# Attention probabilities and the first layer norm's rows turned on VectorE and carried through DRAM, HGRN pairs in 12 slots

## The chip, the cores and the metric

The program runs on one core of one Trainium2 chip. The core has four compute engines here: TensorE (PE, matrix products; PEld is its loading of weights), VectorE (DVE), ScalarE (ACT) and GpSimd (POOL). Each has its own queue and works it in order; semaphores tie the queues together. SyncE (SP) computes nothing: its queue issues nearly all DMA transfers, and a wait in it holds back every transfer behind it. The metric is the device time of one execution in microseconds.

## The reference

One layer of a bidirectional encoder over 256 tokens of width 2048, all in float32. Cut to what this change touches:

```python
h = _layernorm(x, ln_emb_g, ln_emb_b)              # the first layer norm
proj = h @ w_in[l]                                 # c_q, c_kv, f_fw, f_bw, q, i, k_rope, q_mem, g, gates
y_hg  = _hgrn2_branch(...)                         # gated linear recurrence, 8 heads, both directions
y_mla = _mla_branch(...)                           # 8 heads of latent attention
y_mem = _memory_branch(q_mem, mem, mem_w_kv[l])    # 4 heads of attention to 256 memory tokens
merged = sum over b of sigmoid(gate_b) * (y_b @ w_branch_b)
h = _layernorm(ALPHA * h + merged @ w_o[l], ln1_g[l], ln1_b[l])
ff = (jax.nn.silu(h @ w_ffn_gate[l]) * (h @ w_ffn_up[l])) @ w_ffn_down[l]
h = _layernorm(ALPHA * h + ff, ln2_g[l], ln2_b[l])

# inside both attentions, per head:
s = einsum('bqhd,bkhd->bhqk', q, k) * scale
p = softmax(s, axis=-1)
o = einsum('bhqk,bkhd->bqhd', p, v)
```

The output has to agree with this reference within float32 rounding, so every large product is made of three with operands split into a high part (fp32r) and a low remainder.

## The kernel before

The weights arrive as a stream of pieces of 128 x 2048 numbers (1 MB). Every piece n has the same life: SP loads it into one of four buffers `raw` as soon as TensorE has used up piece n - 4 (`load`, L556), ScalarE rounds it to the high part (`split_hi`, L936), VectorE subtracts to the low part (`split_lo`, L1343), TensorE multiplies. The pieces come in phases: mem_k (0 to 7), mem_v (8 to 15), c_q (16 to 19), c_kv (20 to 23), f_fw, f_bw, q_hg, i_hg (24 to 55), uq, uk, uv, k_rope (56 to 63), q_mem (64 to 71), g_hg (72 to 79), gates (80 to 127), branch, w_o, ffn, down.

Up to the piece of branch the order is written as slots. In slot n ScalarE and VectorE split piece n + 2 and then do whatever else the tables give to this slot (`slot`, L1023 and L1568); TensorE, behind piece n, does what `after(n)` (L2241) gives it; SP has other transfers between its loads. Slot n of VectorE may so run beside TensorE's piece n or, where VectorE is behind, n + 1.

**The first layer norm.** The tokens' rows (`h_tok`) are normalised on VectorE in slots 8 to 11, in each slot two blocks of 512 columns of one tile of 128 tokens. The projections need them turned, features on partitions. For this TensorE transposes blocks of 128 x 128 against the identity: behind each of the pieces 11 to 14, two groups of four (`turn`, L2142) into a PSUM bank `side`; ScalarE rounds the bank to `act_hi` (`turned_part`, L998), VectorE subtracts to `act_lo` (`lo_of_turned`, L1388). The first product of c_q waits until all eight groups are split.

**Attention.** Unit u (8 heads of MLA, then 4 of memory) has its scores behind piece s (s from `ATTN_SLOTS`): row maximum on VectorE in slot s + 1, exponential on ScalarE in slot s + 1, normalisation on VectorE in slot s + 2, four transposes of the probabilities on TensorE behind piece s + 2 (L2203), copy of the result by ScalarE in slot s + 3, product with the values behind piece s + 3 (L2210, L2216), split of the result in slot s + 4. The MLA units start at pieces 68, 72, ..., 96, the memory units every third slot after HGRN.

**HGRN.** Four pairs of heads, 13 slots each from slot 49 on; step 10 and step 12 of a pair do nothing. Four slots after step 11 VectorE takes a reciprocal and the gain (`hg_norm`, L1515).

**Turning through DRAM.** Other tensors are already turned without TensorE: VectorE transposes within 32 x 32 squares (`squares`, L1396), SP saves the squares to a DRAM scratch and fetches them back in another order, four fetches of 128 KB, one for each quarter of the partitions (`save`, `fetch`, L608 to L616). So it goes with c_q, c_kv, the forget gates, q_mem, g_hg, the merged branches and the feed-forward columns.

## Time and profile before

| | us |
|---|---|
| median of 3 runs (lowest, highest) | 1716.46 (1715.71, 1716.59) |
| the profiled execution | 1715.36 |
| its span, first to last instruction | 1713.6 |
| TensorE busy in it | 1706.1 |
| VectorE busy | 1157.7 |
| ScalarE busy | 812.5 |
| GpSimd busy | 94.7 |

The span is the time between the first and the last instruction of the profiled execution, so the execution itself is 1.8 us longer. Busy time is the time in which an engine has an instruction under way. TensorE's mean granted clock is 1.00, which is 2.4 GHz.

### The profile page before, as it was taken

The page shows a single profiled execution, that of the slowest core. Times are in us where ns is not written, and L with a number is a line of the kernel's source. Part 1 is how long each engine was busy: PE and PEld are TensorE (multiplying, and loading weights), DVE is VectorE, ACT ScalarE, POOL GpSimd, SP SyncE. Part 2 cuts the span into 40 slices and gives each one's busy share as a digit, 9 for nine tenths or more (in the row PEclk, how much of TensorE's full clock was granted, in tenths as well). Part 3 has the DMA queues.
Part 4 walks back from the last instruction along what each step waited for, and adds up shares of the span by engine and source line. Part 5 has one row for each costly group of instructions (what it writes and reads, how often), then busy time and mean ns, then how long its engine had stood idle before and what let it go on. Part 6 is the DMA issues. An engine that isn't in the chain of part 4 may idle for free.

```text
span 1713.6 us, 20425 instructions
## 1 busy us (share of the span) xinstructions
PE 1706.1 (100%) x8742; PEld 1416.2 (83%) x8742; DVE 1157.7 (68%) x996; ACT 812.5 (47%) x669; POOL 94.7 (6%) x87
## 2 busy tenths in 40 slices
PE   9999999999999999999999999999999999999999
PEld 8888888888878788888888888888888888888886
DVE  4764556677675746444666679888879798655445
ACT  4454555455444535444444526554555545443332
POOL 0000002213021300000000000000000000000000
PEclk9999999999999999999999999999999999999999
DMA  9666875555455567646888958778787876878553
GB/s 364 239 248 214 257 236 202 173 187 171 163 177 178 173 197 260 243 172 221 270 268 261 381 172 266 240 248 251 231 260 238 245 243 164 267 244 307 196 197 123
DMA packets 140250, 391.69 MB, mean 229 GB/s; under 512 B 9088, under 2 KB 60672, under 8 KB 125696
## 3 DMA queue, kind: packets, MB, share of 16 engines
q1 hardware_dynamic: 132448, 370.86, 64.5%
q0 software_dynamic: 2720, 10.49, 3.4%
q10 hardware_dynamic: 4992, 9.05, 1.4%
q8 instruction: 69, 1.13, 0.3%
q14 instruction: 21, 0.17, 0.0%
HBM read 361.91 MB, written 27.79 MB: 227 GB/s over the span
## 4 chain that ended last, share of the span: by engine, by line
PE 98%; DVE 1%; DMA 0%; issue 0%; ACT 0%; POOL 0%; DVEq 0%; POOLq 0%
PE pair L2089 21%; PE pair L2091 21%; PE pair L2090 21%; PE pair L2363 4%; PE pair L2364 4%; PE pair L2365 4%; PE pair L2063 3%; PE side L2343 3%; PE side L2344 3%; PE side L2345 3%; PE pair L2061 1%; PE pair L2343 1%; PE pair L2345 1%; PE pair L2344 1%; PE pair L2073 1%; PE side L2171 1%
## 5 line engine op out<-in xcount | busy, mean ns | idle before, releaser
L1348 DVE TENSOR_TENSOR weight_lo<-raw,weight_hi 128x2048 fp32r<-128x2048 f32 x210 | 482.1, 2298 | 417.8 <-ACT weight_hi L940 416.4
L940 ACT ACTIVATE weight_hi<-raw 128x2048 fp32r<-128x2048 f32 x210 | 402.4, 1916 | 535.5 <-DMA raw<-in_stream 535.2
L2089 PE MATMUL pair<-weight_hi,act_both 128*128 128x512 f32 x928 | 369.3, 398 | 0.6 <-DVE weight_lo L1348 0.6
L2091 PE MATMUL pair<-weight_hi,act_both 128*128 128x512 f32 x928 | 361.7, 390 | 0.0
L2090 PE MATMUL pair<-weight_lo,act_both 128*128 128x512 f32 x928 | 361.4, 389 | 0.0
L2089 PEld LDWEIGHTS pair<-weight_hi,act_both 128*128 128x128 f32 x928 | 174.2, 188 | 36.9 <-issue 1.3
L2091 PEld LDWEIGHTS pair<-weight_hi,act_both 128*128 128x128 f32 x928 | 174.2, 188 | 36.6
L2090 PEld LDWEIGHTS pair<-weight_lo,act_both 128*128 128x128 f32 x928 | 174.4, 188 | 35.6 <-issue 0.2
L1247 ACT ACTIVATE part_hi<-part_raw 128x2048 fp32r<-128x2048 f32 x60 | 113.8, 1912 | 117.0 <-DVE part_raw L1831 48.5
L1811 DVE TENSOR_TENSOR part_lo<-part_raw,part_hi 128x2048 fp32r<-128x2048 f32 x60 | 136.6, 2283 | 38.6 <-ACT part_hi L1247 38.6
L2089 PE MATMUL pair<-weight_hi,ff_both 128*128 128x512 f32 x352 | 136.9, 389 | 0.0
L2090 PE MATMUL pair<-weight_lo,ff_both 128*128 128x512 f32 x352 | 136.9, 389 | 0.0
L2091 PE MATMUL pair<-weight_hi,ff_both 128*128 128x512 f32 x352 | 136.9, 389 | 0.0
L2363 PE MATMUL pair<-weight_hi,act_both 128*128 128x512 f32 x320 | 124.5, 389 | 0.0
L2364 PE MATMUL pair<-weight_lo,act_both 128*128 128x512 f32 x320 | 124.5, 389 | 0.0
L2365 PE MATMUL pair<-weight_hi,act_both 128*128 128x512 f32 x320 | 124.5, 389 | 0.0
L1818 DVE TENSOR_TENSOR weight_lo<-raw,weight_hi 128x2048 fp32r<-128x2048 f32 x40 | 91.4, 2285 | 0.0
L1253 ACT ACTIVATE weight_hi<-raw 128x2048 fp32r<-128x2048 f32 x40 | 76.1, 1903 | 5.4 <-DMA raw<-in_stream 5.4
L2090 PEld LDWEIGHTS pair<-weight_lo,ff_both 128*128 128x128 f32 x352 | 66.1, 188 | 13.8
L2089 PEld LDWEIGHTS pair<-weight_hi,ff_both 128*128 128x128 f32 x352 | 66.1, 188 | 13.8
L2091 PEld LDWEIGHTS pair<-weight_hi,ff_both 128*128 128x128 f32 x352 | 66.1, 188 | 13.5
L2365 PEld LDWEIGHTS pair<-weight_hi,act_both 128*128 128x128 f32 x320 | 60.1, 188 | 12.6
(316 smaller groups left out, 2545.1 us busy)
## 6 DMA issues: line engine op xcount, KB each, us to landing
raw<-in_stream SPq DMA_DIRECT2D x256, 1024.0 KB, 5.4
part_raw<-in_stream SPq DMA_DIRECT2D x30, 1024.0 KB, 7.0
part_raw<-in_stream POOLq DMA_DIRECT2D x10, 1024.0 KB, 10.3
scratch<-spill ACTq DMA_DIRECT2D x32, 256.0 KB, 5.1
ln_rows<-in_ln_rows SPq DMA_DIRECT2D x6, 1024.0 KB, 8.0
gate<-scratch SPq DMA_DIRECT2D x12, 512.0 KB, 6.7
ff_scratch<-ff_blocks SPq DMA_DIRECT2D x11, 512.0 KB, 5.3
ff_land<-ff_scratch SPq DMA_DIRECT2D x44, 128.0 KB, 5.3
```

The costliest lines, as they stand in the source:

```text
L940: act.activation(hi_of(n), raw_of(n), ACT.Copy).then_inc(extra_h if extra(n) else h_ready, 1)
L1247: act.activation(part_hi[:, k % 3, :], part_of(WEIGHT[j]), ACT.Copy).then_inc(part_h, 1)
L1253: act.activation(weight_hi[:, plain_slot(m), :], raw[:, plain_slot(m), :], ACT.Copy).then_inc(plain_h, 1)
L1348: dve.tensor_tensor(lo_of(n), raw_of(n), hi_of(n).bitcast(F32), ALU.subtract)\
L1811: dve.tensor_tensor(part_lo_of(w), part_of(w), part_hi[:, (PRODUCTS * p + j) % 3, :].bitcast(F32), ALU.subtract).then_inc(part_l, 1)
L1818: dve.tensor_tensor(weight_lo[:, plain_slot(m), :], raw[:, plain_slot(m), :], weight_hi[:, plain_slot(m), :].bitcast(F32), ALU.subtract).t ...
L2089: pe.matmul(out, hi[:, k0 + k, tok], w_hi[:, k, :], start=first and k == 0, stop=False)
L2090: pe.matmul(out, hi[:, k0 + k, tok], w_lo[:, k, :], start=False, stop=False)
L2091: mm = pe.matmul(out, lo[:, k0 + k, tok], w_hi[:, k, :], start=False, stop=last and k == 3)
L2363: pe.matmul(out, act_hi[:, a, tok], w_hi[:, k], start=q == 0 and k == 0, stop=False)
L2364: pe.matmul(out, act_hi[:, a, tok], w_lo[:, k], start=False, stop=False)
L2365: mm = pe.matmul(out, act_lo[:, a, tok], w_hi[:, k], start=False, stop=q == 3 and k == 3)
```

## The change

The eight groups of TensorE transposes of the first layer norm and the four transposes of each of the twelve attention units are taken out. In their place VectorE transposes 32 x 32 squares, SP saves these to DRAM and fetches them back turned, and ScalarE and VectorE split (or copy) from the landed buffer in SBUF instead of from PSUM.

For the layer norm this goes by four blocks of 512 columns: block c is transposed in VectorE's slot `LN_BLOCKED[c]` and split in the slot `LN_SPLIT[c]`; the four pieces of c_q wait for one block each. For attention, unit u is saved by SP behind load s + 6, fetched behind load s + 7, copied by ScalarE in slot s + 6, multiplied behind piece s + 6, and its result is split in slot s + 7. A pair of HGRN takes 12 slots. The blocks of q_mem and g_hg have one buffer instead of two. The twenty filler matmuls at the start write all four `side` banks. The identity counts on a semaphore shared with other constants.

```diff
-LN_SLOT = 11
-HG_SLOT, HG_STEPS, PAIRS = FIRST["i_hg"] + 1, 13, 4
+LN_BLOCKED = (11, 12, 12, 13)
+LN_SPLIT = (15, 16, 16, 17)
+HG_SLOT, HG_STEPS, PAIRS = FIRST["i_hg"] + 1, 12, 4
...
+            def carry_prob(n):
+                u = unit_at(n, 6)
+                if u is not None:
+                    sp.wait_ge(p_blocked, u + 1)
+                    sp.dma_start(prob_scratch[u].rearrange("m p e -> p m e"),
+                                 prob_blocks[:].rearrange("p (m e) -> p m e", e=2 * SQ)).then_inc(p_out, 16)
+                u = unit_at(n, 7)
+                if u is not None:
+                    sp.wait_ge(p_out, 16 * (u + 1))
+                    if u:
+                        sp.wait_ge(pt_done, u)
+                    for m in range(QUADS):
+                        src = prob_scratch[u, TT * m:TT * m + TT].rearrange("t (i a) e -> a (t i) e", i=QUADS)
+                        sp.dma_start(prob_land[SQ * m:SQ * m + SQ].rearrange("p (s e) -> p s e", e=2 * SQ), src)\
+                            .then_inc(p_in, 16)
...
+            def save_ln(c):
+                sp.wait_ge(rows_blocked, c + 1)
+                sp.dma_start(ln_scratch[c].rearrange("m p e -> p m e"), ln_blocks[c][:]).then_inc(ln_out[c % 2], 16)
+            def fetch_ln(c):
+                sp.wait_ge(ln_out[c % 2], 16 * (c // 2 + 1))
+                for m in range(QUADS):
+                    src = ln_scratch[c, TT * m:TT * m + TT].rearrange("t (i a) e -> a (t i) e", i=QUADS)
+                    sp.dma_start(ln_land[SQ * m:SQ * m + SQ, c].rearrange("p (s e) -> p s e", e=P), src)\
+                        .then_inc(land_in[c], 16)
...
# ScalarE, slot
+                for c in range(4):
+                    if n == LN_SPLIT[c]:
+                        act.wait_ge(land_in[c], 16 * QUADS)
+                        act.activation(squared(act_hi[:, 4 * c:4 * c + 4, :]), slices(ln_land[:, c]), ACT.Copy)\
+                           .then_inc(turned_h, 1)
-                if LN_SLOT < n <= LN_SLOT + 4:
-                    for b in (2 * (n - 1 - LN_SLOT), 2 * (n - 1 - LN_SLOT) + 1):
-                        turned_part(b, 0)
...
-                u = unit_at(n, 3)
+                u = unit_at(n, 6)
                 if u is not None:
-                    act.wait_ge(p_turned, u + 1)
+                    act.wait_ge(p_in, 16 * QUADS * (u + 1))
...
# VectorE, attention and slot
-                    last.then_inc(p_done, 1)
+                    chain(last)
+                    if u:
+                        dve.wait_ge(p_out, 16 * u)
+                    for t in range(TT):
+                        dst = prob_blocks[:].rearrange("p (m t k b) -> p t k m b", m=QUADS, t=TT, k=2)[:, t]
+                        last = dve.transpose(dst, prob[:, t, :].rearrange("p (k m b) -> p k m b", k=2, m=QUADS))
+                    last.then_inc(p_blocked, 1)
...
+                for c in range(4):
+                    if n == LN_BLOCKED[c]:
+                        dve.wait_ge(h_done, 4 + c + 1)
+                        for t in range(TT):
+                            squares(ln_blocks[c][:], t, h_tok[:, t, c * 512:(c + 1) * 512], rows_blocked)
+                    if n == LN_SPLIT[c]:
+                        dve.wait_ge(turned_h, c + 1)
+                        part = (slice(None), slice(4 * c, 4 * c + 4))
+                        dve.tensor_tensor(squared(act_lo[part]), slices(ln_land[:, c]),
+                                          squared(act_hi[part].bitcast(F32)), ALU.subtract).then_inc(turned_l, 1)
...
# TensorE
-                u = unit_at(n, 2)
+                u = unit_at(n, 6)
                 if u is not None:
-                    pe.wait_ge(p_done, u + 1)
+                    pe.wait_ge(pt_done, u + 1)
                     if u >= 1:
                         pe.wait_ge(y_l, u)
-                    for k in range(2):
-                        for t in range(TT):
-                            at_ = k * T + t * P
-                            mm = pe.transpose(side[3][:, at_:at_ + P], prob[:, t, k * P:(k + 1) * P], ident[:])
-                    mm.then_inc(p_turned, 1)
...
-                if LN_SLOT <= n < LN_SLOT + 4:
-                    for b in (2 * (n - LN_SLOT), 2 * (n - LN_SLOT) + 1):
-                        turn(b, h_tok, 0, h_done)
...
-            pe.wait_ge(turned_l, 8)
-            t_phase("c_q", 4, 4, act_hi, act_lo)
+            pe.wait_ge(const_in, 16 * 8)
+            for j in range(4):
+                n = FIRST["c_q"] + j
+                pe.wait_ge(turned_l, j + 1)
+                t_piece(Nth(n), GROUP["c_q"], j, 4, act_hi, act_lo)
+                after(n)
```

How the queues stand, at the three places where the path through DRAM enters. First SP's queue from the load of piece 12 on, before; `raw` is the buffer of the pieces (those of 128x2x1024 are c_q and later), `h_scratch` keeps the normalised rows for the residual:

```order
L568 DMA raw<-in_stream 128x2048 x4
L568 DMA raw<-in_stream 128x2x1024 x4
L631 DMA h_scratch<-h_tok 128x2048 x2
L568 DMA raw<-in_stream 128x2x1024 x8
L610 DMA turned_scratch<-c_blocks 128x8x128
```

And now, from the first save of the layer norm on; the `ln_blocks` are the four column blocks, the loads between are pieces 16, 17, 18 and 19:

```order
L656 DMA ln_scratch<-ln_blocks_116 128x8x128
L575 DMA raw<-in_stream 128x2x1024
L656 DMA ln_scratch<-ln_blocks_117 128x8x128
L663 DMA ln_land<-ln_scratch 32x8x128 x4
L656 DMA ln_scratch<-ln_blocks_118 128x8x128
L575 DMA raw<-in_stream 128x2x1024
L663 DMA ln_land<-ln_scratch 32x8x128 x4
L656 DMA ln_scratch<-ln_blocks_119 128x8x128
L663 DMA ln_land<-ln_scratch 32x8x128 x4
L575 DMA raw<-in_stream 128x2x1024
L663 DMA ln_land<-ln_scratch 32x8x128 x4
L575 DMA raw<-in_stream 128x2x1024
```

Between the loads of pieces 15 and 19 stand 20 more transfers, each save behind a wait for VectorE and each fetch behind a wait for its save.

Second VectorE's queue from the end of the norms on, before: the split of piece 14 and then, alternately, two subtractions of turned blocks out of PSUM and the split of the next piece; the last row opens the lower bounds of slot 16:

```order
L1385 SCALAR_TENSOR_TENSOR h_tok<-h_tok,small,ln_rows 128x512
L1348 TENSOR_TENSOR weight_lo<-raw,weight_hi 128x2048
L1391 TENSOR_TENSOR act_both<-side,act_both 128x4x128 x2
L1348 TENSOR_TENSOR weight_lo<-raw,weight_hi 128x2048
L1391 TENSOR_TENSOR act_both<-side,act_both 128x4x128 x2
L1348 TENSOR_TENSOR weight_lo<-raw,weight_hi 128x2048
L1391 TENSOR_TENSOR act_both<-side,act_both 128x4x128 x2
L1348 TENSOR_TENSOR weight_lo<-raw,weight_hi 128x2048
L1391 TENSOR_TENSOR act_both<-side,act_both 128x4x128 x2
L1348 TENSOR_TENSOR weight_lo<-raw,weight_hi 128x2048
L1407 TENSOR_TENSOR small<-small 128x16
```

And now, from the same place to the same place:

```order
L1440 SCALAR_TENSOR_TENSOR h_tok<-h_tok,small,ln_rows 128x512
L1454 STREAM_TRANSPOSE ln_blocks_116<-h_tok 128x4x4x32 x2
L1403 TENSOR_TENSOR weight_lo<-raw,weight_hi 128x2048
L1454 STREAM_TRANSPOSE ln_blocks_117<-h_tok 128x4x4x32 x2
L1454 STREAM_TRANSPOSE ln_blocks_118<-h_tok 128x4x4x32 x2
L1403 TENSOR_TENSOR weight_lo<-raw,weight_hi 128x2048
L1454 STREAM_TRANSPOSE ln_blocks_119<-h_tok 128x4x4x32 x2
L1403 TENSOR_TENSOR weight_lo<-raw,weight_hi 128x2048 x2
L1663 TENSOR_TENSOR act_both<-ln_land,act_both 128x4x256
L1403 TENSOR_TENSOR weight_lo<-raw,weight_hi 128x2048
L1663 TENSOR_TENSOR act_both<-ln_land,act_both 128x4x256 x2
L1462 TENSOR_TENSOR small<-small 128x16
```

The transposes stand ahead of the splits of pieces 14, 15 and 16, and the subtraction of block 0 stands behind the split of piece 17, those of blocks 1 and 2 behind that of piece 18.

Third VectorE's queue at the normalisation of an early attention unit, before; `att` and `side` belong to HGRN:

```order
L1348 TENSOR_TENSOR weight_lo<-raw,weight_hi 128x2048
L1504 COPY_PREDICATED att<-masks,side 128x512
L1535 RECIPROCAL small<-small 128x2
L1537 TENSOR_SCALAR prob<-prob,small 128x256 x2
L1348 TENSOR_TENSOR weight_lo<-raw,weight_hi 128x2048
```

And now:

```order
L1403 TENSOR_TENSOR weight_lo<-raw,weight_hi 128x2048
L1559 COPY_PREDICATED att<-masks,side 128x512
L1590 RECIPROCAL small<-small 128x2
L1592 TENSOR_SCALAR prob<-prob,small 128x256 x2
L1598 STREAM_TRANSPOSE prob_blocks<-prob 128x2x4x32 x2
L1403 TENSOR_TENSOR weight_lo<-raw,weight_hi 128x2048
```

Two transposes of 128 x 256 stand behind each unit's normalisation, ahead of the next split.

## Rows read from the trace of the kernel before

**Rows 1.** The head of the page: span, then busy time of each engine.

```profile
span 1713.6 us, 20425 instructions
...
PE 1706.1 (100%) x8742; PEld 1416.2 (83%) x8742; DVE 1157.7 (68%) x996; ACT 812.5 (47%) x669; POOL 94.7 (6%) x87
```

**Rows 2.** Waits of PE: line, whom it waited for, us, times, longest.

```profile
PE side L2203 <- DVE prob L1537: 2.0, 1, 2.0
...
PE pair L2089 <- DVE weight_lo L1348: 0.6, 1, 0.6
```

**Rows 3.** Timeline of PE behind pieces 11 to 16: start, us, what, idle before.

```profile
76.23 1.03 PE L2151 MATMUL side<-ident,h_tok 128*128 128x128 f32 x8
77.02 0.48 PE L2089 MATMUL pair<-weight_hi,mem_both 128*128 128x512 f32 x1
77.33 0.40 PE L2090 MATMUL pair<-weight_lo,mem_both 128*128 128x512 f32 x1
...
95.26 1.04 PE L2151 MATMUL side<-ident,h_tok 128*128 128x128 f32 x8
...
101.62 0.39 PE L2089 MATMUL pair<-weight_hi,act_both 128*128 128x512 f32 x1
...
107.06 0.39 PE L2089 MATMUL pair<-weight_hi,act_both 128*128 128x512 f32 x1
```

**Rows 4.** Timeline of PE at two of the twelve attention units.

```profile
476.49 0.66 PE L2203 MATMUL side<-ident,prob 128*128 128x128 f32 x4 [2.01 <-DVE prob L1537]
...
717.23 0.60 PE L2203 MATMUL side<-ident,prob 128*128 128x128 f32 x4
717.58 0.48 PE L2089 MATMUL pair<-weight_hi,act_both 128*128 128x512 f32 x1
717.89 0.40 PE L2090 MATMUL pair<-weight_lo,act_both 128*128 128x512 f32 x1
```

**Rows 5.** Timeline of DVE ahead of the wait in rows 4.

```profile
465.83 3.34 DVE L1518 RECIPROCAL hg_rs<-hg_rs 128x512 f32<-128x512 f32 x1
```

**Rows 6.** Timeline of DVE, slots 12 to 16.

```profile
83.48 2.28 DVE L1348 TENSOR_TENSOR weight_lo<-raw,weight_hi 128x2048 fp32r<-128x2048 f32 x1
85.69 1.28 DVE L1391 TENSOR_TENSOR act_both<-side,act_both 128x512 fp32r<-128x512 f32 x2
...
104.55 0.17 DVE L1407 TENSOR_TENSOR small<-small 128x16 f32<-128x16 f32 x1
...
108.47 0.29 DVE L1430 TENSOR_SCALAR prob<-prob 128x256 f32<-128x256 f32 x1
```

**Rows 7.** One line's or tile's instructions: count, ns min/median/max, first and last start.

```profile
L1399 DVE STREAM_TRANSPOSE c_blocks<-c_tok x4: 670/688/706, 138.2 to 161.5; 128x512 f32<-128x512 f32 x4
...
L1199 ACT ACTIVATE act_both<-merged_land x4: 1041/1042/1063, 874.4 to 937.8; 128x1024 fp32r<-128x1024 f32 x4
L1694 DVE TENSOR_TENSOR act_both<-merged_land,act_both x4: 1219/1221/1222, 887.5 to 939.6; 128x1024 fp32r<-128x1024 f32 x4
```

**Rows 8.** Timeline of SP: three loads from piece 17 on, and one fetch.

```profile
89.12 13.06 SPq L568 DMA_DIRECT2D raw<-in_stream  x3
...
156.63 2.20 SPq L616 DMA_DIRECT2D c_land<-turned_scratch  x4
```

**Rows 9.** Windows: busy by engine, then PEclk, DMA share, GB/s.

```profile
142.00:144.00 2.00, 2.00 (x10) 1.66 (x9) 1.51 (x1) 0.00 (x0) 0.00 (x0) 1.00 1.03 422
182.25:184.75 2.50, 2.50 (x12) 2.07 (x12) 0.82 (x1) 1.68 (x2) 0.00 (x0) 1.00 1.16 250
179.50:188.75 9.25, 9.25 (x43) 7.65 (x42) 5.94 (x6) 4.75 (x6) 0.00 (x0) 1.00 1.03 331
```

**Rows 10.** Timeline of ACT: the rounding of piece 17.

```profile
94.16 1.92 ACT L940 ACTIVATE weight_hi<-raw 128x2048 fp32r<-128x2048 f32 x1 [3.46 <-DMA raw<-in_stream]
```

**Rows 11.** Windows, as rows 9, in the filler matmuls at the start.

```profile
2.00:3.00 1.00, 1.00 (x7) 1.00 (x6) 0.00 (x0) 0.02 (x1) 0.00 (x0) 1.00 0.86 242
6.00:7.00 1.00, 1.00 (x11) 1.00 (x11) 1.00 (x1) 0.00 (x0) 0.00 (x0) 1.00 0.96 389
```

More of the change, by code:

```diff
@@ L331, in encoder_program @@
         root_ready = sem("root_ready")
+        ln_out = [sem(f"ln_out{i}") for i in range(2)]
         h_done = sem("h_done")
@@ L393, in encoder_program @@
         ff_out = sem("ff_out")
[L394 removed]
+        land_in = [sem(f"land_in{i}") for i in range(5)]
         part_in = [sem(f"part_in{i}") for i in range(8)]
@@ L626, in fetch_c @@
                 fetch(j, c_land[:, j], c_in)
-            loads(12, 20)
+            def save_ln(c):
[7 more added lines that the diff above has]
+                        .then_inc(land_in[c], 16)
+            loads(12, 16)
+            save_ln(0)
+            loads(16, 17)
+            save_ln(1)
+            fetch_ln(0)
+            save_ln(2)
+            loads(17, 18)
+            fetch_ln(1)
+            save_ln(3)
+            fetch_ln(2)
+            loads(18, 19)
+            fetch_ln(3)
+            loads(19, 20)
             sp.wait_ge(h_done, 8)
@@ L671, in _ @@
                 load(Nth(HG_END + 10 + k))
-            load(Nth(HG_END + 12))
+                carry_prob(HG_END + 10 + k)
+            loads(HG_END + 12, HG_END + 13)
             first = FIRST["branch"]
@@ L2140, in four_blocks, with turn @@
                 mm.then_inc(piece_used, 1)
-            def turn(b, src, k0, rows):
+            def turn(b):
                 t, k = b // 4, 4 * (b % 4)
-                if b == 0 and not k0:
-                    pe.wait_ge(ident_in, 16)
-                pe.wait_ge(rows, k0 + b + 1)
+                pe.wait_ge(h_done, 8 + b + 1)
                 if b >= 4:
-                    pe.wait_ge(turned_l, k0 + b - 3)
+                    pe.wait_ge(turned_l, 4 + b - 3)
                 for j in range(4):
-                    mm = pe.transpose(turn_bank(b)[:, j * P:(j + 1) * P], src[:, t, (k + j) * P:(k + j + 1) * P],
+                    mm = pe.transpose(turn_bank(b)[:, j * P:(j + 1) * P], z[:, t, (k + j) * P:(k + j + 1) * P],
                                       ident[:])
@@ L2265, in _ @@
             for j in range(20):
-                pe.matmul(side[3][:, 0:P], ones[:], ones[:], start=True, stop=True)
+                pe.matmul(side[j // 4 % 4][:, j % 4 * P:(j % 4 + 1) * P], ones[:], ones[:], start=True, stop=True)
             for n in range(EARLY):
```

124 lines of the change are left out of this document (59 added, 65 removed).

## The prediction

> **What bounds the kernel now.** I read the head of the page first, then the waits of TensorE, then the stretches that the change touches, engine by engine. The head [rows 1] shows TensorE busy through 1706.1 of 1713.6 us. Its waits in the stretches concerned [rows 2] are two: 2.0 us in an attention transpose and 0.6 us much later. So whatever leaves TensorE's queue shortens the kernel by its own length, and what leaves any other engine shortens nothing, unless TensorE then waits for it. The question is therefore what TensorE loses, and what it must wait for in exchange.
>
> **What leaves TensorE.** Two sets of transposes go.
>
> The first is the layer norm's: 8 transposes behind each of four pieces of 2048 columns. In [rows 3] the next piece starts 77.02 - 76.23 = 0.79 us after the transposes do, and its first matmul takes 0.31 us to the next instead of 0.23, so 0.87 us each time, 3.5 us for four. Without them pieces 12 to 16 would start at 76.23 + 5.44 per piece (24 matmuls of 0.2267 us; 101.62 to 107.06 in [rows 3] is one piece): 81.7, 87.1, 92.5 and, for piece 16, the first of c_q, 98.0 in place of 101.62.
>
> The second is the probabilities': 4 transposes for each of 12 units. In [rows 4] they take 717.58 - 717.23 = 0.35 us, and the matmul behind them 0.08 us more than usual: 0.43 us, 5.2 us for twelve. With them goes the wait of 2.0 us in [rows 2, 4]. There PE stood behind VectorE, which had just done a reciprocal of 3.34 us [rows 5] and the transposes of the q_mem rows. The replacement (product with the values) comes four pieces later than these transposes did, and with 12 slots a pair the reciprocal moves from the slot of those transposes (77) to slot 76. I take this wait as gone: 7.2 us gained in attention.
>
> **What the layer norm's new path costs.** This decides the sign, so I follow it in the order in which the queues now stand. All times are on the clock of the trace of before.
>
> VectorE is no earlier than before. It works through norms without a pause until 83.48 [rows 6]; then come the two transposes of column block 0, 0.65 us each by their spacing (a row gives 0.688 each with the overlap [rows 7]): 84.8. The split of piece 14 follows (2.2 us to the next row [rows 6]) until 87.0, one moment before TensorE wants it at 87.1; column blocks 1 and 2 are ready at 88.3 and 89.6, the split of piece 15 at 91.8 (wanted 92.5), block 3 at 93.1. None of these makes TensorE wait, but the first has a margin of only 0.1 us.
>
> SP's queue is in order, so every save and fetch holds back the loads behind it. Save 0 goes out at 84.9, load 16 behind it at 85.3 instead of about 82.7, then save 1, fetch 0 (four issues, 2.2 us of SP's time [rows 8]), save 2, and only then load 17, at about 92 instead of 89.1 [rows 8]. Behind it stand fetch 1, save 3, fetch 2, and then load 18.
>
> From 84.9 on the transfers run back to back, so bytes decide. Up to the end of load 17 these are three saves, one fetch and two loads, 4 x 0.524 + 2 x 1.049 = 4.2 MB; up to the end of load 18, four saves, three fetches and three loads, 6.8 MB. The rows of 512 B move slower than weights: a load alone runs at 422 GB/s, a fetch of this form in a stretch of its own at 250, and two loads with a fetch and a save between them at 331 [rows 9]. I take the mixed 331, since it is nearest to what stands in the queue here, and 250 and 422 as the two ends. Around the bytes of a single load stand 2.6 us (issue at 89.12, ScalarE's start at 94.16 [rows 8, 10], less 1.049 MB at 422 GB/s); an estimate from it is 1.5 us ahead of the first byte and 0.7 behind the last, and the 0.4 us left over may belong to either side.
>
> With 331 GB/s the stream starts at 86.4 and load 17 is there at 86.4 + 12.7 + 0.7 = 99.8. ScalarE rounds it (1.9 us to 101.7) and then block 0 (1.04 [rows 7]); VectorE subtracts for piece 17 (2.2, until 103.9) and then for block 0 (1.22 [rows 7]): 105.1. Piece 16 starts there and not at 98.0: TensorE stands 7.1 us. Load 18 is there at 86.4 + 20.6 + 0.7 = 107.7; ScalarE until 109.6, VectorE's split until 111.8, block 1 until 113.1. Piece 17 needs block 1, so it starts at 113.1 against 107.06 before [rows 3]: 6.0 us late, with the 3.5 us of the removed transposes already counted in it.
>
> Behind that it holds: block 2 is done 1.2 us after block 1, and piece 18 starts 5.4 us after piece 17. For piece 19, fetch 3 and load 19 follow load 18 (1.57 MB, 4.8 us at 331 GB/s: in at 112.5); the lower bounds and angles on VectorE, in the slot of blocks 1 and 2, take 4.2 us (104.55 to 108.76 [rows 6]) and end near 118.5, then the split (120.7) and block 3 (121.9); the piece is due at 124.0, a margin of 2 us. The two saves of h_scratch stand ahead of load 20 in both kernels.
>
> With the ends: at 422 GB/s load 18 comes in at 86.4 + 16.2 + 0.7, piece 17 starts at 108.7, 1.6 us late; at 250 GB/s it is 119.8, 12.7 us late.
>
> **Costs put at nothing.** VectorE's new work for the probabilities (two transposes of 128x256 a unit, about half of 1.3 us) lies beside pieces of over 6 us; without that cover it would be 12 x 0.7. The saves and fetches of a unit, 0.26 MB each way, have about three pieces (over 18 us) from the transposes to the rounding in slot u + 6; SP pays 2.2 us for the four issues of a fetch [rows 8] and less than 1 for a save, in the time in which it waits for a weight buffer to come free. HGRN pairs lose an empty slot, no instruction; packing and taking keep their distances in slots, and a unit of attention ends 7 slots after its scores instead of 4, the last one at slot 126 instead of 127 (HGRN, which it follows, ends four slots sooner). The filler matmuls at the start write four banks instead of one and are as many. If HGRN's denser slots did make TensorE wait, the largest single piece is the reciprocal, 3.34 us [rows 5].
>
> **Sum.** +6.0 (layer norm) - 5.2 - 2.0 (attention) = -1.2 us. The profiled execution took 1715.36 us, 1.1 below the median of the runs, so I add the sum to the median: 1716.46 - 1.2 = 1715.3, and since each unproven zero above can only cost, I raise it to 1716: no change that can be measured (0.2% is 3.4 us).
>
> **A rule that speaks against the change.** The trace has no long pause of TensorE in its middle; the granted clock reads 1.00, the 2.4 GHz level, in every stretch read. At the start, after idleness, 7 of the small filler matmuls fit in one us and 11 four us later [rows 11], though the column reads 1.00 in both. The Trainium skill, page "TensorE: Matmul & The Clock Gate", section "Why this matters for your kernels", warns that a pause of TensorE between bursts of matmuls brings the clock back to its lower level. The new pause before piece 16 would be such a one; by that rule the piece runs slower after it.
>
> **Rivals.**
> 1. The path fits: transfers run at 422 GB/s or interleave better, piece 17 is 0 to 2 us late (1.6 at 422 GB/s). Then 1 - 7.2 = -6.2, 1710. For it: all DMA rows at that rate for weights; against it, the 512 B rows at 250. Chance 0.22 for all that ends below -3.4.
> 2. The stream is slow: at 250 GB/s 12.7 us are lost, 12.7 - 7.2 = +5.5, 1722. It decides (slower than before by 0.2%) from about 270 GB/s down, where piece 17 starts 10.6 us late: 6.8 MB in 25.2 us. For it: more than half of the bytes are 512 B rows, in the calibrating stretch a third. Chance 0.22.
> 3. The clock falls in the pause before piece 16. At half speed the piece takes 10.9 us from 105.1, until 116.0, and piece 17 starts there, 2.9 us later than by my sum: +1.7, 1718; with a slowed piece 17 as well, up to +4.4. Against it: the column shows no fall in any stretch read. Chance 0.08, half of it slower.
> 4. The attention wait of 2.0 us stays under another name, or HGRN's 12 slots make one of up to 3.3 us: +0.8 to +4.1, 1717 to 1721. For it: VectorE stands several us behind in the slots with a reciprocal; against it: no wait of TensorE on the packing in the trace. Chance 0.10, half of it slower.
> That the change doesn't do what it says is no rival: in the order of the new kernel's queues no transpose of prob or h_tok stands on TensorE.
>
> My forecast itself, within 3.4 us: 0.38 left, and with the halves of rivals 3 and 4 that stay within, 0.47. Faster 0.22; slower 0.22 + 0.04 + 0.05 = 0.31. The likeliest case alone spans 1713 to 1720; for 8 in 10 I take 1709.5 to 1723, nearly all of rivals 1 and 2.
>
> **What would show it.** Right: TensorE's list of waits gets one of about 7 us before piece 16 and one of 2 to 4 before piece 17, on VectorE's subtraction in act_both, with load 17 and 18 landing near 99 and 107; the transposes' lines and the wait on prob are gone; from piece 20 to the end nothing differs but about 7 us in attention. Wrong: piece 17 starts before 109 or after 117; a new wait on prob_t or hg_mult; loads 17 and 18 leave SP much earlier or later than 92 and 102.

## The result, and the profile after

The kernel after takes 1728.48 us (median of 4 runs, 1727.70 to 1730.44), the kernel before beside it on the same chip 1716.53 (1715.71 to 1716.66): the ratio is 1.0068, with a 95% interval of 1.0056 to 1.0081. It is slower by 12 us, where I had forecast no measurable change (1716) and a range up to 1723. The profiled execution took 1730.44, its span is 1728.7.

The head of the page, which answers to [rows 1]:

```profile
span 1728.7 us, 20392 instructions
...
PE 1702.9 (99%) x8662; PEld 1411.6 (82%) x8662; DVE 1172.0 (68%) x1024; ACT 812.5 (47%) x665; POOL 93.3 (5%) x87
```

TensorE is busy 3.2 us less (1706.1 before), and still the span is 15.1 us longer, so it must stand idle some 18 us more. Its list of waits, which answers to [rows 2], says where (line, whom it waited for, us, times, longest; two rows of 1.0 and 0.6 us stand in both kernels' lists and are left out):

```profile
PE pair L2150 <- issue: 9.8, 1, 9.8
PE side L2261 <- ACT prob_t L1232: 7.0, 1, 7.0
PE pair L2150 <- DVE act_both L1663: 2.3, 1, 2.3
PE pair L2134 <- ACT rope_x L1025: 1.2, 1, 1.2
```

The wait of 2.0 us on `prob` [rows 2, 4] is gone, and four stand there instead, 20.3 us together: 18.3 more, as the two lines of the head ask for. The timeline of TensorE shows the first and the third before pieces 16 and 17, the second behind piece 102 (start, us, what, idle before):

```profile
97.84 0.39 PE L2152 MATMUL pair<-weight_hi,mem_both 128*128 128x512 f32 x1
108.01 0.76 PE L2150 MATMUL pair<-weight_hi,act_both 128*128 128x512 f32 x1 [9.78 <-issue]
108.57 0.63 PE L2151 MATMUL pair<-weight_lo,act_both 128*128 128x512 f32 x1
108.99 0.63 PE L2152 MATMUL pair<-weight_hi,act_both 128*128 128x512 f32 x1
...
117.50 0.50 PE L2150 MATMUL pair<-weight_hi,act_both 128*128 128x512 f32 x1 [2.29 <-DVE act_both L1663]
...
653.63 2.07 PE L2261 MATMUL side<-prob_t,v_mla 128*128 128x256 f32 x4 [6.99 <-ACT prob_t L1232]
655.14 0.99 PE L2150 MATMUL pair<-weight_hi,act_both 128*128 128x512 f32 x1
```

The "issue" of 9.8 us names no releaser, but the next instructions do: piece 16 starts when VectorE has subtracted block 0, 106.69 + 1.22 = 107.91 on VectorE's row below. Behind each pause the matmuls are slow: 108.57 to 108.99 is 0.42 us from one to the next, where a piece of [rows 3], 5.44 us for 24 matmuls, has 0.23. The windows show why (busy by engine, then granted clock, DMA share, GB/s):

```profile
92.00:98.00 6.00, 6.00 (x28) 4.83 (x26) 3.07 (x3) 1.92 (x1) 0.00 (x0) 1.00 1.15 339
98.00:107.80 9.80, 0.23 (x2) 0.00 (x0) 3.32 (x2) 2.86 (x2) 0.00 (x0) 0.65 1.03 273
107.80:111.20 3.40, 3.19 (x8) 2.55 (x9) 0.10 (x1) 0.00 (x0) 0.00 (x0) 0.51 1.16 239
111.20:114.90 3.70, 3.70 (x18) 2.96 (x16) 0.88 (x1) 2.84 (x3) 0.00 (x0) 1.00 1.03 308
117.40:121.20 3.80, 3.70 (x10) 2.91 (x11) 3.56 (x12) 1.40 (x4) 0.00 (x0) 0.58 0.99 415
653.60:657.60 4.00, 3.97 (x10) 3.17 (x11) 2.19 (x1) 3.64 (x3) 0.00 (x0) 0.54 0.00 0
```

The granted clock is 0.51 in the first stretch of piece 16, 0.58 in that of piece 17 and 0.54 behind the wait in attention, near the level of 1.2 GHz; before, it read 1.00 in every stretch read.

**The layer norm's path.** ScalarE, then VectorE:

```profile
92.12 1.92 ACT L993 ACTIVATE weight_hi<-raw 128x2048 fp32r<-128x2048 f32 x1 [8.57 <-DMA raw<-in_stream]
102.54 1.91 ACT L993 ACTIVATE weight_hi<-raw 128x2048 fp32r<-128x2048 f32 x1 [8.50 <-DMA raw<-in_stream]
104.35 1.04 ACT L1092 ACTIVATE act_both<-ln_land 128x1024 fp32r<-128x1024 f32 x1
```

```profile
104.48 2.29 DVE L1403 TENSOR_TENSOR weight_lo<-raw,weight_hi 128x2048 fp32r<-128x2048 f32 x1 [8.11 <-ACT weight_hi L993]
106.69 1.22 DVE L1663 TENSOR_TENSOR act_both<-ln_land,act_both 128x1024 fp32r<-128x1024 f32 x1
114.02 2.29 DVE L1403 TENSOR_TENSOR weight_lo<-raw,weight_hi 128x2048 fp32r<-128x2048 f32 x1 [6.11 <-ACT weight_hi L993]
```

ScalarE waits 8.5 us for load 17, rounds it, and only then block 0; VectorE follows in the same order. SP's queue, which issues those transfers:

```profile
84.84 0.38 SPq L656 DMA_DIRECT2D ln_scratch<-ln_blocks  x1
85.27 0.58 SPq L575 DMA_DIRECT2D raw<-in_stream  x1
...
92.34 1.71 SPq L575 DMA_DIRECT2D raw<-in_stream  x1
94.09 3.15 SPq L663 DMA_DIRECT2D ln_land<-ln_scratch  x4
97.28 0.45 SPq L656 DMA_DIRECT2D ln_scratch<-ln_blocks  x1
98.48 5.35 SPq L663 DMA_DIRECT2D ln_land<-ln_scratch  x4
103.88 0.45 SPq L575 DMA_DIRECT2D raw<-in_stream  x1
```

Save 0, load 16 and load 17 go out when I said they would (84.84, 85.27, 92.34), and load 18 at 103.88.

**The wait in attention.** ScalarE again, around slot 102:

```profile
636.45 1.92 ACT L993 ACTIVATE weight_hi<-raw 128x2048 fp32r<-128x2048 f32 x1 [3.67 <-DMA raw<-in_stream]
647.93 1.91 ACT L993 ACTIVATE weight_hi<-raw 128x2048 fp32r<-128x2048 f32 x1 [9.56 <-DMA raw<-in_stream]
649.85 1.28 ACT L1203 ACT_TABLE_LOAD   x1
651.15 1.91 ACT L1203 ACTIVATE g_land<-g_land 128x2048 f32<-128x2048 f32 x1
652.96 0.61 ACT L1232 ACTIVATE prob_t<-prob_land 128x512 f32<-128x512 f32 x1
```

TensorE wants unit 7's probabilities from 646.6 on. Their copy (652.96) is the last thing in ScalarE's slot 102, behind the split of piece 104 and behind the sigmoid of `g_land`, which the change has moved into this slot (`HG_END` + 2 is now 102, was 106). And the split itself is late, since SP issued load 104 only at 641.48, behind its wait for HGRN's last norm (the first row, from SP's list of waits) and eight fetches for q_mem:

```profile
SPq L641 <- DVE q_hg L1575: 4.8, 1, 4.8
...
630.82 1.98 SPq L591 DMA_DIRECT2D prob_land<-prob_scratch  x4
637.68 3.76 SPq L641 DMA_DIRECT2D qm_land<-turned_scratch  x8
641.48 5.56 SPq L575 DMA_DIRECT2D raw<-in_stream  x3
```

### The profile page after: what moved, and what is told of

It reads as the page before. It is cut to its first block, busy times and chain, and to the rows that moved or that the text cites. A ratio compares the mean times of both kernels' runs of the same rounds, so it can differ in the third digit from the quotient of the medians.

```text
span 1728.7 us, 20392 instructions
## 1 busy us (share of the span) xinstructions
PE 1702.9 (99%) x8662; PEld 1411.6 (82%) x8662; DVE 1172.0 (68%) x1024; ACT 812.5 (47%) x665; POOL 93.3 (5%) x87
## 4 chain that ended last, share of the span: by engine, by line
PE 93%; DVE 3%; DMA 2%; ACT 1%; SPq 1%; issue 1%; POOL 0%; ACTq 0%; DVEq 0%; POOLq 0%
PE pair L2150 20%; PE pair L2151 19%; PE pair L2152 19%; PE pair L2417 4%; PE pair L2416 4%; PE pair L2415 4%; PE side L2397 3%; PE side L2396 3%; PE side L2395 3%; PE pair L2124 2%; DMA raw<-in_stream 2%; DVE weight_lo L1403 1%; PE pair L2122 1%; PE pair L2397 1%; PE pair L2396 1%; PE pair L2395 1%
## 5 line engine op out<-in xcount | busy, mean ns | idle before, releaser
L2150 PEld LDWEIGHTS pair<-weight_hi,act_both 128*128 128x128 f32 x928 | 175.3, 189 | 50.9 <-issue 11.9
L2152 PEld LDWEIGHTS pair<-weight_hi,act_both 128*128 128x128 f32 x928 | 175.0, 189 | 37.1
L2151 PEld LDWEIGHTS pair<-weight_lo,act_both 128*128 128x128 f32 x928 | 175.5, 189 | 36.3 <-issue 0.7
L2151 PEld LDWEIGHTS pair<-weight_lo,ff_both 128*128 128x128 f32 x352 | 66.1, 188 | 13.5
L2416 PEld LDWEIGHTS pair<-weight_lo,act_both 128*128 128x128 f32 x320 | 60.0, 188 | 12.6
```

Source lines behind the costliest of these rows:

```text
L2150: pe.matmul(out, hi[:, k0 + k, tok], w_hi[:, k, :], start=first and k == 0, stop=False)
L2151: pe.matmul(out, hi[:, k0 + k, tok], w_lo[:, k, :], start=False, stop=False)
L2152: mm = pe.matmul(out, lo[:, k0 + k, tok], w_hi[:, k, :], start=False, stop=last and k == 3)
L2416: pe.matmul(out, act_hi[:, a, tok], w_lo[:, k], start=False, stop=False)
```

## Experiments

Where a gain or a loss sits is read in one way throughout: the start of the same matmul in two traces, subtracted. The table gives it for all kernels but that of experiment 3: the start of pieces 16, 17, 18 and 20 (before: 101.62, 107.06, 112.50, 123.38), then how much later than before the matmul of piece 101 starts that stands at 636 us before, and the last products.

| kernel | 16 | 17 | 18 | 20 | late at 636 | late at the end | ratio to before, 95% interval |
|---|---|---|---|---|---|---|---|
| after | 108.01 | 117.50 | 124.68 | 135.56 | 7.2 | 15.1 | 1.0068 (1.0056, 1.0081) |
| 1, attention part alone | 101.72 | 107.16 | 112.60 | 123.48 | -6.2 | 3.6 | 1.0012 (1.0003, 1.0021) |
| 2, layer norm part alone | 108.81 | 119.20 | 124.77 | 135.65 | 11.9 | 12.0 | 1.0062 (1.0049, 1.0074) |
| 4, copy first | 108.48 | 118.66 | 124.24 | 135.12 | 6.9 | 5.9 | 1.0018 (1.0010, 1.0027) |
| 5, norm blocks first | 100.20 | 108.75 | 116.28 | 131.18 | 2.4 | 11.7 | 1.0060 (1.0048, 1.0073) |
| 6, loads first | 101.84 | 112.00 | 117.62 | 128.50 | 0.2 | 7.8 | 1.0043 (1.0031, 1.0056) |
| 7, filled pauses | 107.97 | 116.59 | 122.17 | 133.05 | 3.5 | 11.2 | 1.0075 (1.0062, 1.0089) |
| 8, all reordered | 99.18 | 106.55 | 116.52 | 129.78 | 1.3 | 0.3 | 0.9997 (0.9988, 1.0006) |
| 9, norm by TensorE, copy first | 101.78 | 107.22 | 112.66 | 123.54 | -6.2 | -6.9 | 0.9951 (0.9939, 0.9963) |
| 10, reordered again | 100.68 | 109.37 | 116.55 | 131.41 | 3.3 | 3.3 | 1.0003 (0.9994, 1.0011) |
| 11, long rows | 107.37 | 116.68 | 122.30 | 133.18 | 4.5 | 13.2 | 1.0074 (1.0058, 1.0089) |
| 12, long rows, reordered | 98.30 | 107.30 | 116.47 | 131.34 | 2.8 | 1.8 | 1.0006 (0.9997, 1.0016) |

Each row of starts is one profiled execution. How far two of them differ by themselves shows in experiment 3 (HGRN alone, no layer norm and no prob path, in a paragraph of its own below): its code up to piece 16 is that of before, and piece 16 starts at 102.80, 1.2 us later.

### 1 and 2: each half of the change alone

Experiment 1 takes the kernel after and gives the layer norm back to TensorE; experiment 2 takes it and gives attention and HGRN's 13 slots back. The core of the edits:

```diff
 # 1
-                pe.wait_ge(turned_l, j + 1)          # behind pieces 11 to 14 now: turn(b, h_tok, 0, h_done)
+            pe.wait_ge(turned_l, 8)
...
 # 2
-                u = unit_at(n, 6)
-                    pe.wait_ge(pt_done, u + 1)
+                u = unit_at(n, 2)
+                    pe.wait_ge(p_done, u + 1)        # then four transposes, as before; HG_STEPS 13
```

> The kernel after with the first layer norm's rows turned by TensorE again, as before; probabilities through DRAM and HGRN in 12 slots stay. Theory (two places lose the time: the pause before pieces 16 and 17, and ScalarE's slot 102, where unit 7's copy of the probabilities stands behind a late split and the gate's sigmoid): the traces put +12.2 us at the first place and +2.9 net behind it, so 1716.5 + 2.9 = 1719.4 us. Rival (the layer norm's path is the whole loss, and what stands behind it is a consequence of the late start): the attention part keeps its gain, 1709 to 1711 us. Rival (the prob transfers and HGRN in 12 slots are what costs): 1724 us or more.

Measured: 1718.03 us beside 1715.94 for before.

> The kernel after with attention as before (TensorE turns the probabilities, HGRN pairs take 13 slots); only the first layer norm's rows go through DRAM. Theory: the pause before pieces 16 and 17 with its slow matmuls is there in full and nothing behind it gives it back, 1716.5 + 12.2 = 1728.7 us. Rival (later loads catch up, since from piece 20 on the stream has slack): under 1720 us.

Measured: 1726.75 us beside 1715.94. The two theories hold within 2 us, and the three rivals fall: the losses of the halves in the traces, 3.6 and 12.0 us, add to 15.6, the whole change loses 15.1. What the late start costs stays lost to the end (12.27 at piece 20, 12.0 at the end of experiment 2), and slot 102 collides without it too: in experiment 1 TensorE's longest wait is

```profile
PE side L2228 <- ACT prob_t L1204: 7.8, 1, 7.8
```

The wait on rope_x (1.2 us) is not in experiment 1's list and is in experiment 2's (0.7), so it belongs to the late layer norm, not to attention. In ScalarE's queue of the kernel after, the copy that TensorE waits for (`rope_x`, 356.30) stands behind a split that starts at 354.48, after 3.71 us of waiting for its load; before, that split starts at 341.02, after 2.42. The load is thus 13.5 us later, where piece 20 is 12.2 us late. Why it loses the further 1.3 us is not shown.

### 3: HGRN in 12 slots alone

```diff
-HG_SLOT, HG_STEPS, PAIRS = FIRST["i_hg"] + 1, 13, 4
+HG_SLOT, HG_STEPS, PAIRS = FIRST["i_hg"] + 1, 12, 4
```

> The kernel before with one edit: HGRN pairs take 12 slots instead of 13, probabilities still turned by TensorE. Theory: the 13th slot of a pair held no instruction, and unit 7's copy stands in slot 99, ahead of the end of HGRN at 100, so no collision: 1716.5 us, within 2. Rival (the denser HGRN costs by itself, pairs wait for each other): 1720 us or more.

Measured: 1714.07 us beside 1715.94, ratio 0.9987 (0.9978 to 0.9996): no loss, and if anything a gain of about 2 us. The list of waits of this kernel is two rows long, and the 2.0 us on `prob` [rows 2] is not among them:

```profile
PE side L2266 <- POOL ones L883: 1.0, 1, 1.0
PE pair L2089 <- DVE weight_lo L1348: 0.6, 1, 0.6
```

So that wait goes by the 12 slots alone, without touching a transpose, as the order of the slots would have it: VectorE's reciprocal of 3.34 us [rows 5] no longer stands in the slot ahead of a transpose that waits for it.

### 4: the copy of the probabilities first in its slot

```diff
             def slot(n):
+                u = unit_at(n, 6)
+                if u is not None:
+                    act.wait_ge(p_in, 16 * QUADS * (u + 1))
+                    ...                                     # the copy to prob_t, moved up from attention(n)
...
                 split_hi(Nth(n + LOOK))
```

> The kernel after with ScalarE's copy of the probabilities moved to the head of its slot, before the split of the piece two ahead and the gate's sigmoid. Theory: the 7.0 us wait of TensorE after piece 102 goes, and with it the slow matmuls behind it: 1728.5 - 7.0 to 8.6 = 1720 to 1721.5 us. Rival (the split of piece 104 itself is what is late, and TensorE would wait for that instead): at most 3 us go, 1725.5 us. Rival (the fetch of the probabilities lands late): nothing goes, 1728.5 us.

Measured: 1719.57 us, ratio 1.0018 against 1.0068, so some 8.6 us go; in the traces 15.1 - 5.9 = 9.2. The theory holds: 7.0 us are the wait, and the other 2.2 the slow matmuls behind it, at a granted clock of 0.54 there. ScalarE now has the copy done at 639.3, before it waits for load 104:

```profile
636.36 1.92 ACT L993 ACTIVATE weight_hi<-raw 128x2048 fp32r<-128x2048 f32 x1 [4.04 <-DMA raw<-in_stream]
638.62 0.63 ACT L1083 ACTIVATE prob_t<-prob_land 128x512 f32<-128x512 f32 x1 [0.34 <-DMA prob_land<-prob_scratch]
647.44 1.92 ACT L993 ACTIVATE weight_hi<-raw 128x2048 fp32r<-128x2048 f32 x1 [8.19 <-DMA raw<-in_stream]
```

The split of piece 104 is as late as it was (647.44), and TensorE does not wait for it: the load is late, but what costs time is only what stands behind it in ScalarE's queue.

### 5, 6 and 8: other orders on the layer norm's path

Experiment 5 rounds each block ahead of the next split, on ScalarE and VectorE alike; experiment 6 keeps ScalarE and VectorE as in the kernel after and changes SP's order; experiment 8 does the first, the copy of experiment 4, and a similar order of SP.

```diff
 # 5 (ScalarE; VectorE alike)
+                for c in range(4):
+                    if n == LN_SPLIT[c]: ...                # round block c
                 split_hi(Nth(n + LOOK))
-                for c in range(4):
-                    if n == LN_SPLIT[c]: ...
 # 6 (SP)
             save_ln(1)
+            loads(17, 18)
             fetch_ln(0)
             save_ln(2)
-            loads(17, 18)
             fetch_ln(1)
+            loads(18, 19)
             save_ln(3)
             fetch_ln(2)
-            loads(18, 19)
+            loads(19, 20)
             fetch_ln(3)
-            loads(19, 20)
 # 8: 4, 5, and on SP
             fetch_ln(0)
-            save_ln(2)
             loads(17, 18)
+            save_ln(2)
             fetch_ln(1)
+            loads(18, 19)
             save_ln(3)
             fetch_ln(2)
-            loads(18, 19)
+            loads(19, 20)
             fetch_ln(3)
-            loads(19, 20)
```

> The kernel after with one reordering inside a slot: ScalarE and VectorE round the layer norm's block before they split the piece two ahead (LN_SPLIT's two operations moved ahead of split_hi and split_lo). DMAs and SP's order stay. Theory A (piece 16 waits because block 0, which is there by about 97, stands on ScalarE behind the split of piece 17, whose load lands at 102.5): piece 16 starts near 102 and piece 17 near 109, so 10 of the 12.2 us go, about 1718.5 us. Rival B (the DMA queues as a whole are too slow, so block 0 itself lands late): piece 16 stays near 108 and the time near 1728.

Measured: 1726.49 us, near the rival's 1728, but not for its reason. Piece 16 starts at 100.20, earlier than expected, and piece 17 at 108.75, as expected; yet the 10 us I promised do not come. Piece 18 wants load 18 as much as piece 16 wants block 0, and that load is rounded at 111.89, hardly earlier than in the kernel after (112.06); pieces 17, 18 and 20 are 1.7, 3.8 and 7.8 us late. The lateness has moved on by a piece or two. My expectation stopped at piece 17, and that was the mistake.

> The kernel after with SP's order changed alone: load 17 stands ahead of the fetch of block 0 and the save of block 2, load 18 ahead of the save of block 3 and the fetch of block 2, load 19 ahead of the fetch of block 3. The conversions stay behind the splits. Theory A (load 17 lands late since SP and the queues do fetches and saves first): load 17 lands some 4 us earlier, the split of piece 17 with it, block 0 lands later but by 100, piece 16 starts near 104: 3 to 6 us go, 1722.5 to 1725.5 us. Rival B (bytes per us set it, order does not): within 2 us of 1728.5.

Measured: 1723.16 us, within the theory's range. Load 17 is rounded at 96.36 instead of 102.54, piece 16 starts at 101.84 instead of 108.01. Piece 17 now waits for load 18 (rounded at 106.58) and block 1, and starts at 112.00.

> The kernel after with both reorderings within the slot (the layer norm's block before the split; the copy of the probabilities at the head of the slot) and SP's loads 17 to 19 each ahead of the next save or fetch. Theory: the transposes' gain stands (3.4 + 6.8 to 8 us) and both pauses go: 1716.5 - 3.4 - 6.8 + about 1.5 for the wait at the rope = 1705 to 1709 us, faster than both kernels. Rival (DMA throughput moves the pause to piece 17 or 18): 1710 to 1716 us.

Measured: 1715.56 us, the time of before to within 0.1% (0.9988 to 1.0006). The theory's 1705 to 1709 falls, the rival has it: pieces 16 and 17 are early (99.18, 106.55), piece 18 starts 4.0 us late and piece 20 6.4 us.

### 7: matmuls in the pauses

```diff
+                for i in range((76, 24, 0, 0)[j]):
+                    pe.matmul(side[0][:, 0:T], mem_hi[:, i % KD, 0:P], mem_hi[:, i % KD, :], start=True, stop=True)
                 pe.wait_ge(turned_l, j + 1)
```

> The kernel after with 76 matmuls of 128x256 ahead of piece 16's wait and 24 ahead of piece 17's, on the memory tile, results unused, so that TensorE's pauses hold work. Theory (part of the loss is the granted clock, 0.51 to 0.65 after the pauses): pieces 16 and 17 run at full clock, their matmuls at 0.23 us from the start; piece 17's start is set by the split of its load and stays, so about 1.5 us go: 1727 us. Rival (the slow matmuls are not the clock but late operands): matmuls stay at 0.43 us, and the time at 1728.5 or above.

Measured: 1729.13 us, ratio 1.0075 (1.0062 to 1.0089); by the time alone the rival (1728.5 or above) would stand, but the whole time tells nothing, since an effect of 1.5 us is inside the interval. The windows tell it, for the same two stretches of pieces 16 and 17 as above:

```profile
107.80:111.20 3.40, 3.40 (x18) 2.83 (x18) 0.00 (x0) 0.04 (x1) 0.00 (x0) 1.00 1.15 256
...
117.40:121.20 3.80, 3.80 (x18) 3.17 (x17) 3.49 (x13) 2.31 (x4) 0.00 (x0) 1.00 1.00 414
```

The clock is 1.00 where it was 0.51 and 0.58, 18 matmuls end where 8 and 10 did. So the slow matmuls are the clock, and here it is TensorE's idleness that brings it down. What it costs is in the table: from the start of piece 17 to that of piece 18 the kernel after takes 7.18 us, this one 5.58, before 5.44. That is 1.6 to 1.7 us. Piece 16's slow matmuls cost nothing, since piece 17 waits for block 1 anyway. The Trainium skill, page "TensorE: Matmul & The Clock Gate", section "Why this matters for your kernels", warns of pauses between bursts of matmuls; these traces agree (0.51 behind the pause of 9.8 us, 1.00 where it is filled).

### 9: the version that the experiments point to

Experiments 1 and 4 together:

```diff
 # as in 1, the first layer norm
+                if LN_SLOT <= n < LN_SLOT + 4:
+                    for b in (2 * (n - LN_SLOT), 2 * (n - LN_SLOT) + 1):
+                        turn(b, h_tok, 0, h_done)
 # as in 4, at the head of ScalarE's slot
+                u = unit_at(n, 6)
+                    ...
```

> Experiments 1 and 4 together: the first layer norm's rows turned by TensorE as before, probabilities through DRAM, HGRN in 12 slots, ScalarE's copy of the probabilities at the head of its slot. Theory (the parts add): experiment 4's trace ends 9.2 us earlier than the kernel after, experiment 1's 11.5 us earlier, so 15.1 - 9.2 - 11.5 - about 1.3 for the wait at the rope, which only the runs with the layer norm through DRAM show and which is in the 11.5 already: -5.6 us, 1710 to 1711 us, faster than both kernels. Rival (without the earlier pause slot 102 collides in another way, as the load of piece 104 comes later against it): 1713 us or more.

Measured: 1708.42 us (1707.91 to 1708.81) beside 1715.62, ratio 0.9951 (0.9939 to 0.9963): faster than before by about 7 us, than the kernel after by about 20. The theory holds, and the rival (1713 or more) falls. TensorE's list is short again:

```profile
PE side L2284 <- POOL ones L910: 1.0, 1, 1.0
PE pair L2115 <- DVE weight_lo L1375: 0.6, 1, 0.6
```

### 10, 11 and 12: is it order, the short rows, or the bytes?

Experiment 10 changes experiment 8's order twice more. Experiments 11 and 12 take the kernel after and experiment 8 and move the layer norm's blocks in rows of 4 KB; the blocks come back permuted, so these two compute something else with the same bytes.

```diff
 # 10, on 8 (SP; and block 2 is rounded behind the split of piece 18)
+            save_ln(2)
             loads(17, 18)
-            save_ln(2)
             fetch_ln(1)
             loads(18, 19)
-            save_ln(3)
             fetch_ln(2)
+            save_ln(3)
 # 11 and 12
-                sp.dma_start(ln_scratch[c].rearrange("m p e -> p m e"), ln_blocks[c][:]).then_inc(ln_out[c % 2], 16)
+                sp.dma_start(ln_scratch[c].rearrange("m p e -> (m p e)").rearrange("(q f) -> q f", q=P), ...
-                    src = ln_scratch[c, TT * m:TT * m + TT].rearrange("t (i a) e -> a (t i) e", i=QUADS)
+                    src = ln_scratch[c, TT * m:TT * m + TT].rearrange("t p e -> (t p e)").rearrange("(a f) -> a f", a=SQ)
```

> Experiment 8 with two more changes of order: the save of block 2 ahead of load 17 and its fetch ahead of the save of block 3; block 2 is rounded behind the split of piece 18 (blocks 0, 1 and 3 stay ahead of the splits). Theory (what is left of the pause in experiment 8, +6.4 us at piece 19, is the split of piece 18 waiting on ScalarE for block 2, and not the rate of the DMA engines): piece 18 starts 2 to 4 us earlier than there, 1711.5 to 1713.5 us. Rival (the DMA engines are the limit, over 90 of 100 busy through the stretch, and any order only moves the lateness from one tile to another): 1714.5 to 1717 us.

Measured: 1717.31 us, ratio 1.0003; the rival has it, 0.3 us above its range. Piece 18 starts where it did in experiment 8 (116.55), piece 17 is later, and piece 20 is 8.0 us late, with block 3 now the last to come: its fetch leaves SP at 113.4 us, 7.9 us later than in the kernel after.

> The kernel after with the layer norm's blocks saved and fetched in rows of 4 KB instead of 512 bytes, the same bytes by the same queue in the same order; the blocks come back permuted, so c_q and what follows is computed on permuted rows. Theory (the short rows are what makes the stretch slow: 273 GB/s there, against 422 GB/s while only the weights' long rows run): load 17 lands some 4 us earlier, load 18 some 5, and 7 to 10 of the 12.2 us go: 1718 to 1721 us. Rival (the bytes themselves, or SP's waits for a save to land before its fetch, set it): within 2 us of 1728.5.

Measured: 1728.18 us, as the rival said. In the trace 2.4 us less are lost by piece 20 (9.8 for 12.2), which the times cannot tell. The DMA side of the stretch from 85 to 112 us, first in the kernel after, then here (packets and bytes of the hardware queue, share of the 16 engines):

```profile
DMA packets 9336, 7.56 MB, mean 280 GB/s; under 512 B 364, under 2 KB 8512, under 8 KB 9335
...
q1 hardware_dynamic: 9335, 7.54, 103.1%
```

```profile
DMA packets 2378, 8.25 MB, mean 306 GB/s; under 512 B 368, under 2 KB 368, under 8 KB 2376
...
q1 hardware_dynamic: 2377, 8.23, 97.0%
```

A quarter of the packets brings 9% more bytes per us, and the engines are nearly as full (97% for 103%), so SP's waits are not what holds the stream back. The Trainium skill, page "DMA: Bandwidth & Descriptors", section "Specifications", gives 512 bytes as enough for the full rate of a transfer; here rows of that size come within 9% of rows of 4 KB, but neither mixture has the 422 GB/s of a load alone.

> Experiment 8 (all reorderings, with the copy of the probabilities at the head of its slot) with the same long rows of 4 KB for the layer norm's blocks, which come back permuted. Theory (short rows): what is left of experiment 8's pause, 6.4 us and the 2.4 us of the transposes before it, goes but for 1 or 2 us: 1708 to 1710 us. Rival (bytes or waits): 1714 to 1717 us as experiment 8.

Measured: 1717.28 us, ratio 1.0006 (0.9997 to 1.0016): the rival again, 0.3 us above its range.

Every other order and the longer rows leave piece 20 between 5.1 and 9.8 us late, and the rate in the stretch at 255 to 306 GB/s. An estimate from these rows: a piece of c_q lasts 5.44 us, and while the blocks are on their way each piece needs a load and a block out and back, 2.1 MB; 5.44 us at 306 GB/s bring 1.66 MB. By this estimate the stretch cannot keep pace, whatever stands first; of the orders tried, the best took 7 of the 12 us away. That fewer bytes would cure it was not tried.

Why this mixture of loads, saves and fetches moves no faster, when a load alone has 422 GB/s [rows 9], stays open. The windows narrow it down. First two of the kernel after, then two of experiment 11:

```profile
91.00:92.50 1.50, 1.50 (x8) 1.23 (x8) 1.50 (x3) 0.38 (x1) 0.00 (x0) 1.00 1.10 344
99.00:101.00 2.00, 0.00 (x0) 0.00 (x0) 0.00 (x0) 0.00 (x0) 0.00 (x0) 0.98 1.23 207
```

```profile
96.00:98.00 2.00, 2.00 (x10) 1.68 (x9) 0.00 (x0) 0.00 (x0) 0.00 (x0) 1.00 1.03 406
98.00:100.00 2.00, 1.10 (x5) 0.56 (x3) 0.00 (x0) 0.00 (x0) 0.00 (x0) 1.00 1.06 215
```

In the second of each pair fetch 1 is on its way: by the trace's semaphores three of its four transfers land at 100.4 to 101.8 us in the kernel after and at 99.8 to 100.9 in experiment 11. There the engines are full at half the rate of a load, with short rows (207 GB/s) as with long ones (215). In the first row it is mostly save 1 that moves, in the same short rows, at 344. So the stream is slow while a fetch is on its way, whatever the length of its rows. Each of a fetch's four transfers fills 32 of the 128 partitions; whether that is the reason was not tested.

## Why the prediction was wrong

The forecast was +6.0 - 7.2 = -1.2 us, the trace says +15.1. Step by step:

- **What leaves TensorE: right.** Just before piece 16 TensorE is 3.4 us ahead of before (3.5 predicted). Attention gains 7.1 us in experiment 9 (from +0.2 at piece 16 to -6.9), against 7.2 predicted, 2.0 of it the wait; in experiment 3 that wait goes by the 12 slots alone, one of the two reasons I gave.
- **The layer norm's path: mechanism right, two sizes off.** The order of events is the one I wrote down: load 17, its split, block 0, piece 16; load 18, its split, block 1, piece 17; then a constant lateness. The mis-sized term is the mixed rate. I took 331 GB/s. Load 18 was there at 112.06 instead of 107.7, so 6.8 MB took 25.0 us from 86.4, 272 GB/s, and piece 17 started at 117.5 instead of 113.1: 4.4 us. The row that I calibrated with [rows 9] has a third of its bytes in saves and fetches, this stretch more than half; I named that as the reason for rival 2 and still took the nearest row as the middle, when it should have been the upper side. What I said of the short rows fell: rows of 4 KB bring 9% (experiment 11), and the 250 GB/s are those of a fetch and not of short rows. The save behind that fetch, in rows of the same length, has 345 GB/s (before, 185.00 to 185.75 us); part of it is even in the row, since 2.5 us at 250 GB/s are 0.63 MB and the fetch has 0.524.
- **The clock: rival 3 happened too, and the two add.** I gave it 8 in 100 because the column showed no fall before, but before had no such pause to show one. I had priced it at 2.9 us by way of piece 16, the whole piece at half speed; in the trace only its first seven matmuls are slow, and what counts is piece 17, 1.6 to 1.7 us by experiment 7. So the layer norm costs 6.0 + 4.4 + 1.7 = 12.1; measured 12.2.
- **"Costs put at nothing": the step that failed.** I counted three pieces of cover for the way of a unit's probabilities through DRAM, and the DMA did keep to that: in experiment 4 the copy waits 0.34 us for its fetch. What I did not follow was the slot in which ScalarE takes them. With HGRN's end four slots earlier, unit 7's copy falls into slot `HG_END` + 2, behind a sigmoid and behind the split of the one load that SP holds back for HGRN and q_mem. It costs 9.2 us, 7.0 of waiting and 2.2 of slow matmuls behind it, and with it attention loses 3.6 instead of gaining 7 (experiments 1 and 9, which put its cost at 10.5). That the slot moved because of HGRN's 12 slots is read from the tables; the path through DRAM with 13 slots was not run. I had named "a new wait on prob_t" as a sign of error, but gave it no price and no chance: the wait that rival 4 prices at up to 3.3 us is another, on VectorE's reciprocal.
- **A wait on rope_x of 1.2 us** came with the late layer norm and was in no case of mine: again a copy on ScalarE that stands behind the split of a late load.

Together -1.2 + 4.4 + 1.7 + 9.2 + 1.2 = 15.3, and 15.1 were measured in the trace. That they meet so closely is partly luck: single traces differ by 1 us, and the profiled execution is the slowest of its four, 3 us further from before than the medians (12.0). Which step is smaller in the other runs is not known. With the layer norm's rate and clock right the forecast would have been about +5, 1721 to 1722, in the range; slot 102 put it outside.

## What to carry to other kernels

When a change moves a phase by some slots, list for each engine everything that falls into the same slot afterwards, and which load each of these stands behind: an operation that is ready early but queued last is late. When transfers are put beside a stream, compare what a piece needs in bytes with what a piece's time can bring at a mixed rate; where it needs more, the order moves the lateness about and takes only part of it away, and here the work was better left to the engine that had it. Test the halves of a change apart, and the repair of each: here one half, with a single copy moved to the head of its slot, was worth 7 us, and neither the whole change nor that half as it stood showed it.

## What the runs showed of the hardware that I had not expected

- The four issues of one fetch take SP 3.08, 3.15, 5.35 and 1.78 us in the loaded stretch, against 2.20 in [rows 8], and every load behind them in the queue goes out that much later. What holds an issue was not tested.
- Rows of 4 KB instead of 512 bytes raised the rate only from 280 to 306 GB/s, at a quarter of the packets; while a fetch was on its way, the rate was about half that of a load with either (207 and 215 GB/s).
- A pause of 9.8 us brought the granted clock to 0.51 in the stretch behind it, one of 2.3 us, shortly after, to 0.58, and one of 7.0 us in attention to 0.54.
